# Moving the weight casts and the input copies of a fused decoder layer to other tiles of the pass

## The chip, the cores and the metric

The kernel runs on all 8 cores of one Trainium2 chip, each with the same program on its own share of the sequence; no core waits for another. The metric is device time in microseconds of the slowest core.

## The reference

One decoder layer on x (2, 8192, 1024) in float32: a half-step SwiGLU FFN, a mixer, a second half-step FFN, each between two RMSNorms.

```python
def swiglu(x, w_gu, w_down):
    gate, up = jnp.split(x @ w_gu, 2, axis=-1)
    return (jax.nn.silu(gate) * up) @ w_down

x = x + 0.5 * rms_norm(swiglu(rms_norm(x, ffn1_pre_g), ffn1_w_gu, ffn1_w_down), ffn1_post_g)
y = hybrid_mixer(rms_norm(x, mix_pre_g), w_in, ..., w_o)   # RG-LRU channels || sliding-window attention
x = x + rms_norm(y, mix_post_g)
x = x + 0.5 * rms_norm(swiglu(rms_norm(x, ffn2_pre_g), ffn2_w_gu, ffn2_w_down), ffn2_post_g)
```

D_MODEL is 1024, D_FF 2816, the window 128. The weights come as float32 and are used as bf16.

## The kernel before

**Passes.** A core works through tiles of 512 positions. `NSTEP` is 18: passes 0 and 1 are done together, passes 2 to 17 one by one. A pass s is the FFN of one tile, and beside it, in the same stretch of time, the recurrence of the tile before it, the norms of the next tile and, from pass 11 on, attention. The order of the work is written out by hand. `schedule()` gives each pass 22 gate/up tiles, `("gu", s, j)` at the whole positions 0 to 21, and 8 tiles of the down projection, `("down", s, m)` at 22 to 29. The side work is put between them at the positions in `PLACES[s]`; passes 3 to 10 all use `PLACES[3]`. Every engine walks the one list that results and takes the entries that concern it, in that order.

**Weights on the way to TensorE.** A gate/up tile needs 512 KB of bf16 weights, a down tile two halves of 352 KB, a projection (`lp`, `q`, `k`, `v`, `gp`, `op`) 256 KB. They go through a ring of `NSLOT` = 5 slots of SBUF. SyncE's queue (SP) issues the load of use u + 5 as soon as TensorE has done use u, and TensorE waits for it ahead of the first matmul of the use. In passes 2 to 12 these loads read bf16 copies in DRAM. x tiles of the next pass (`xload`, eight of 256 KB) go through the same queue, as do the saves of the recurrence (`zst`, `hst`, `hs`) from pass 9 on.

**Chunks.** The bf16 copies of `w_in`, `w_o` and of the second FFN's weights are made by casting DMAs from DRAM to DRAM, issued by GpSimd (POOL). `cast_plan()` hands them out, six to a pass from pass 2 on, at tile numbers `slots`: a number n below 22 is gate/up tile n, a larger one is down tile n - 22. There are 56: 18 of `w_in` and `w_o` (256 KB of bf16 written, twice that read), 22 of `wgu2` (512 KB written, 1 MB read), 16 of `wd2` (352 KB written, 704 KB read). So passes 2 to 4 have the small ones, passes 5 to 7 six large ones each, pass 8 four large ones and two of `wd2`, passes 9 and 10 six of `wd2`, pass 11 the last two. In `chunk(s, n)` POOL waits until TensorE has finished the gate half of gate/up tile n (or the first half of the down tile) and issues the DMA.

**Copies.** `xcopy(n, m)` is a plain DRAM to DRAM copy of 256 KB of the last three input tiles into `z_save`, three of them in each of the passes 2 to 9. It has no wait of its own: POOL issues it as soon as it gets there. Only `zg(0)` in pass 12 waits for the last one.

**POOL's order.** In passes 2 to 10 POOL has only chunks and copies, and in pass 10 also `hg(0)` at position 7.26, a gather of saved activations. It waits for `up[10, 21]`, the end of the last gate/up tile, and what POOL has after it waits with it.

Of the kernel before, what the change touches and what calls it, by code (L numbers as in the profile page):

```python
# [61 lines left out]
        21.96, 25.97, 27.67], "ls": [21.05, 23.95, 27.05, 29.85], "hs": [22.4, 28.55, 30.9, 30.9], "yend": [.52],  # L62
        "yn": [.41], "xload": [10.1, 10.82, 12.24, 12.24, 13.27, 14.29, 15.32, 16.94], "hg": [7.26], "xcopy": [8.94,
        22.68, 23.07], "sq f": [15.6, 17.76, 18.92, 20.08, 21.24, 22.5, 23.56, 24.72], "fin f": [25.8], "nr f":
        [24.94, 27.12, 27.86, 29.56]},
    11: {
        "yr": [-0.79, -0.34, -0.34, -0.34, .4, .4, .4, 1.52], "zst": [2.55, 5.79, 9.58, 11.13], "sq mx": [.83, 1.7,
# [227 lines left out]
def cast_plan():  # L295


    chunks = [("w_in", "win", n, 0, 1024) for n in range(4, 14)] + [("w_o", "wo", n, 0, 1024) for n in range(8)]
    chunks += [("w_2", "wgu2", j, 0, 2048) for j in range(NJ)]
    chunks += [("w_2", "wd2", m, h * HJ * 128, HJ * 128) for m in range(8) for h in range(2)]  # L300
    plan = {(0, 4 + 4 * n): [("w_lru", "win", n, 0, 1024)] for n in range(4)}
    slots = (0, 4, 8, 21, 25, 29)
    for n, chunk in enumerate(chunks):
        plan.setdefault((2 + n // 6, slots[n % 6]), []).append(chunk)
    return plan
# [34 lines left out]
def emit(nc, known):  # L340
# [27 lines left out]
    down_turn = {p[1:]: n for n, p in enumerate(p for p in order if p[0] == "down")}  # L368
    down_at = {n: p for p, n in down_turn.items()}
    casts = cast_plan()  # L370
    cast_total = {}
    for chunks in casts.values():
# [1165 lines left out]
```

## Time and profile before

| | us |
|---|---|
| median of 3 runs (2661.31 to 2837.97) | 2810.98 |
| the profiled execution | 2660.73 |
| its span, slowest core (core 0) | 2659.2 |
| spans of the eight cores | 2645.5 to 2659.2 |

| engine | busy us | share |
|---|---|---|
| TensorE (PE) | 2538.3 | 95% |
| VectorE (DVE) | 1543.0 | 58% |
| ScalarE (ACT) | 1443.7 | 54% |
| GpSimd (POOL) | 212.5 | 8% |

The profile is of one execution, of its slowest core. Busy time is that of matmuls; the loading of weights into the array runs beside it. An idle time of an engine comes with what ended it, here written `<-DMA s_ring<-bd`: a load from the bf16 copy `bd` of the down weights into a ring slot. `bgu` is the copy of the gate and up weights, `bwin` of `w_in`.

### The profile page before, as it was taken

What the parts mean: (1) busy time and instruction counts of PE and PEld (TensorE: products, weight loads), DVE (VectorE), ACT (ScalarE), POOL (GpSimd) and SP (SyncE); (2) the same over time, 40 slices, a digit from 0 to 9 for tenths busy, and PEclk for the clock granted to TensorE, in tenths of its full rate; (3) what the DMA queues carried; (4) which work ended last, traced back from release to release, by engine and by line L of the source; (5) the groups of instructions that cost most, each with busy time, mean ns of one, the idle gap of its engine ahead of it and who ended that gap; (6) DMA issues with size and microseconds to landing.
All of it is one profiled execution on the core that took longest, in us unless ns stands there. A gap on an engine that the chain in (4) does not pass through costs nothing.

```text
span 2659.2 us, 41486 instructions; the slowest of 8 cores (2645.5 to 2659.2 us)
## 1 busy us (share of the span) xinstructions
PE 2538.3 (95%) x11880; PEld 1151.6 (43%) x12120; DVE 1543.0 (58%) x2468; ACT 1443.7 (54%) x2421; POOL 212.5 (8%) x262
## 2 busy tenths in 40 slices
PE   6999999999999999999999999999999999899797
PEld 2444444444444444444444444444444444344343
DVE  3430776464656564656565765776855767567352
ACT  3122585546464637373736675785773757557421
POOL 1110000000000000000000000001222322000000
PEclk9999999999999999999999999999999999899898
DMA  9876567676868686768777655645557575364444
GB/s 212 166 149 139 144 162 191 177 187 171 203 171 209 168 214 166 219 169 241 186 241 194 207 185 178 205 152 187 166 165 230 171 241 158 121 203 141 152 153 132
DMA packets 177243, 480.50 MB, mean 181 GB/s; under 512 B 27712, under 2 KB 36032, under 8 KB 173568
## 3 DMA queue, kind: packets, MB, share of 16 engines
q1 hardware_dynamic: 135072, 356.67, 42.9%
q0 software_dynamic: 41952, 121.16, 22.0%
q8 instruction: 107, 1.75, 0.3%
q14 instruction: 112, 0.92, 0.1%
HBM read 454.72 MB, written 93.06 MB: 206 GB/s over the span
## 4 chain that ended last, share of the span: by engine, by line
PE 86%; DVE 4%; DMA 4%; issue 3%; ACT 3%; DVEq 0%; ACTq 0%; SPq 0%; POOLq 0%; POOL 0%
PE ps L602 24%; PE ps L572 24%; PE ps L578 23%; PE ps L558 9%; PE ps L618 2%; DMA s_ring<-bd 2%; PE ps L590 1%; PE ps L633 1%; PE ps L681 1%; PE ps L691 1%; DVE s_y L979 1%; DVE s_hnf L1019 1%; DVE s_X L982 1%; DMA s_ring<-wgu 1%; DVE s_ycat L1127 0%
## 5 line engine op out<-in xcount | busy, mean ns | idle before, releaser
L572 PE MATMUL ps<-s_hnf,s_ring 128*128 128x512 bf16 x3093 | 751.3, 382 | 26.4 <-DVE s_hnf L1019 11.2
L578 PE MATMUL ps<-s_hnf,s_ring 128*128 128x512 bf16 x3109 | 747.1, 381 | 3.1
L602 PE MATMUL ps<-s_act,s_ring 128*128 128x512 bf16 x2936 | 665.1, 380 | 10.0 <-DMA s_ring<-bd 5.5
L740 ACT ACTIVATE s_sg<-ps 128x512 f32<-128x512 f32 x396 | 235.7, 595 | 515.5 <-PE ps L572 489.8
L965 DVE SCALAR_TENSOR_TENSOR s_sg<-s_sg,ps 128x512 f32<-128x512 f32 x396 | 271.1, 685 | 408.7 <-ACT s_sg L740 408.2
L572 PEld LDWEIGHTS ps<-s_hnf,s_ring 128*128 128x128 bf16 x3168 | 307.1, 98 | 401.1 <-issue 47.8
L578 PEld LDWEIGHTS ps<-s_hnf,s_ring 128*128 128x128 bf16 x3168 | 311.2, 98 | 377.1 <-issue 6.7
L602 PEld LDWEIGHTS ps<-s_act,s_ring 128*128 128x128 bf16 x2992 | 291.2, 98 | 362.3 <-issue 17.8
L971 DVE TENSOR_TENSOR s_act<-ps,s_sg 128x512 bf16<-128x512 f32 x374 | 258.6, 691 | 73.3 <-PE ps L578 44.3
L558 PE MATMUL ps<-s_hnm,s_ring 128*128 128x512 bf16 x813 | 194.9, 383 | 6.9 <-DVE s_hnm L1019 3.8
L794 ACT ACTIVATE s_sqn<-s_X 128x512 bf16<-128x512 f32 x256 | 155.3, 624 | 61.8 <-DVE s_X L982 45.4
L749 ACT ACTIVATE s_y<-ps 128x512 f32<-128x512 f32 x136 | 80.3, 591 | 179.3 <-PE ps L602 179.1
L1019 DVE SCALAR_TENSOR_TENSOR s_hnf<-s_X,s_vec,s_rs_n 128x512 bf16<-128x512 f32 x136 | 93.3, 745 | 141.7 <-ACT s_rs_n L810 141.3
L979 DVE SCALAR_TENSOR_TENSOR s_y<-s_y,s_gh,s_rs_y 128x512 f32<-128x512 f32 x136 | 101.2, 744 | 71.7 <-ACT s_rs_y L773 71.7
L558 PEld LDWEIGHTS ps<-s_hnm,s_ring 128*128 128x128 bf16 x832 | 81.4, 98 | 106.5 <-issue 11.7
L816 ACT ACTIVATE s_xl<-ps 128x512 f32<-128x512 f32 x64 | 38.2, 596 | 156.0 <-DVE s_xl L1026 120.5
L618 PE MATMUL ps<-s_sqn,s_ones 128*128 128x512 bf16 x319 | 85.7, 392 | 30.0 <-ACT s_sqn L794 16.0
L740 ACT ACT_TABLE_LOAD x70 | 89.8, 1283 | 33.9 <-PE ps L572 32.9
L1034 DVE SCALAR_TENSOR_TENSOR s_xc<-s_xl,s_vec,s_xc 128x512 f32<-128x512 f32 x128 | 96.0, 750 | 12.1 <-DVE s_xc L1034 0.5
L982 DVE TENSOR_TENSOR s_X<-s_X,s_y 128x512 f32<-128x512 f32 x128 | 88.6, 692 | 14.7 <-DVE s_y L979 1.8
L1072 DVE TENSOR_TENSOR_SCAN s_hseq<-s_a_t,s_hsin,s_i_t 128x512 f32<-128x512 f32 x64 | 82.2, 1284 | 15.7 <-DMA h_save<-s_hseq 7.0
L1019 DVE SCALAR_TENSOR_TENSOR s_hnm<-s_X,s_vec,s_rs_n 128x512 bf16<-128x512 f32 x120 | 83.4, 745 | 10.5 <-ACT s_rs_n L810 10.2
(164 smaller groups left out, 2170.9 us busy)
## 6 DMA issues: line engine op xcount, KB each, us to landing
s_ring<-bgu SPq DMA_DIRECT2D x286, 512.0 KB
s_ring<-bd SPq DMA_DIRECT2D x208, 352.0 KB
s_ring<-bwin SPq DMA_DIRECT2D x114, 256.0 KB
s_X<-xs SPq DMA_DIRECT2D x80, 256.0 KB, 4.4
z_save<-s_X SPq DMA_DIRECT2D x32, 512.0 KB, 5.6
s_ring<-wgu POOLq DMA_DIRECT2D x22, 512.0 KB
bgu<-s_ring SPq DMA_DIRECT2D x22, 512.0 KB, 7.8
bgu<-wgu POOLq DMA_DIRECT2D x22, 512.0 KB, 9.5
```

The source lines that it names most:

```text
L558: ins = pe.matmul(bank[:, 0:rhs.shape[2]], lhsT=slot(key)[:, kk * 128:(kk + 1) * 128], rhs=rhs[:, kk, :], start=(kk == 0), stop=(kk == 7))
L572: ins = pe.matmul(bg[:], lhsT=w[:, kk * 256:kk * 256 + 128], rhs=hnf[s % 2][:, kk, :], start=(kk == 0), stop=(kk == 7))
L578: ins = pe.matmul(bu[:], lhsT=w[:, kk * 256 + 128:kk * 256 + 256], rhs=hnf[s % 2][:, kk, :], start=(kk == 0), stop=(kk == 7))
L602: ins = pe.matmul(bank[:], lhsT=w[:, kk % HJ * 128:(kk % HJ + 1) * 128], rhs=act_of(s, kk), start=(kk == 0), stop=(kk == NJ - 1))
L618: ins = pe.matmul(bank[:], lhsT=ones[:], rhs=sqn[kk][:], start=(kk == 0), stop=(kk == n - 1))
L740: ac.activation(out=sg[n % 2][:], in_=ps[2 * (n % 2)][:], func=AF.Tanh, scale=0.5).then_inc(*S["sig"](s, j))
L794: ac.activation(out=sqn[m][:], in_=src, func=AF.Square).then_inc(*S["osq"](kind, t, m))
L965: ve.scalar_tensor_tensor(out=sg[n][:], in0=sg[n][:], scalar=1.0, in1=ps[2 * n][:], op0=ALU.add, op1=ALU.mult).then_inc(*S["gmul"](s, j))
L971: ve.tensor_tensor(out=act_of(s, j), in0=ps[2 * n + 1][:], in1=sg[n][:], op=ALU.mult).then_inc(*S["act"](s, j))
L979: ve.scalar_tensor_tensor(out=ym, in0=ym, scalar=gh[:, g + m:g + m + 1], in1=rs[:], op0=ALU.mult, op1=ALU.mult).then_inc(*S["ya"](s, m))
L982: ve.tensor_tensor(out=xt, in0=xt, in1=ym, op=ALU.add).then_inc(*S["yb"](s, m))
L1019: ve.scalar_tensor_tensor(out=dst, in0=src, scalar=vec[:, col + kk:col + kk + 1], in1=rs_of(kind)[:], op0=ALU.mult, op1=ALU.mult).then_inc ...
```

## The change

Two things are edited. In `PLACES[3]` the three `xcopy` positions go from 8.94, 22.68 and 23.07 to 2.5, 10.5 and 14.5. In `cast_plan()` the last three of the six tile numbers go from 21, 25, 29 to 12, 16, 20: from the last gate/up tile and the down tiles 3 and 7 to gate/up tiles 12, 16 and 20. Nothing else is changed: the chunks, their order, their waits' kind and the copies are the same, and the lists of the other engines too. `PLACES[2]`, with the copies of pass 2, stays.

```diff
-        "yn": [.41], "xload": [10.1, 10.82, 12.24, 12.24, 13.27, 14.29, 15.32, 16.94], "hg": [7.26], "xcopy": [8.94,
-        22.68, 23.07], "sq f": [15.6, 17.76, 18.92, 20.08, 21.24, 22.5, 23.56, 24.72], "fin f": [25.8], "nr f":
+        "yn": [.41], "xload": [10.1, 10.82, 12.24, 12.24, 13.27, 14.29, 15.32, 16.94], "hg": [7.26], "xcopy": [2.5, 10.5, 14.5], "sq f": [15.6, 17.76, 18.92, 20.08, 21.24, 22.5, 23.56, 24.72], "fin f": [25.8], "nr f":
         [24.94, 27.12, 27.86, 29.56]},
...
     plan = {(0, 4 + 4 * n): [("w_lru", "win", n, 0, 1024)] for n in range(4)}
-    slots = (0, 4, 8, 21, 25, 29)
+    slots = (0, 4, 8, 12, 16, 20)
     for n, chunk in enumerate(chunks):
         plan.setdefault((2 + n // 6, slots[n % 6]), []).append(chunk)
```

## Rows read from the trace of the kernel before

**Rows 1.** Cores view: span, mean granted TensorE clock
```profile
core 0: 2659.2 us, clock 0.985
```

**Rows 2.** The page, busy time of each engine, share of the span, instructions
```profile
PE 2538.3 (95%) x11880; PEld 1151.6 (43%) x12120; DVE 1543.0 (58%) x2468; ACT 1443.7 (54%) x2421; POOL 212.5 (8%) x262
```

**Rows 3.** Waits of TensorE, core 0: line, releaser, total us, times, longest
```profile
PE ps L618 <- ACT s_sqn L794: 16.0, 16, 4.2
...
PE ps L602 <- DMA s_ring<-bd: 5.5, 6, 2.1
...
PE ps L558 <- DMA s_ring<-bwin: 1.0, 1, 1.0
```

**Rows 4.** Waits of TensorE, core 1
```profile
PE ps L602 <- DMA s_ring<-bd: 0.2, 1, 0.2
```

**Rows 5.** Timeline of TensorE, core 0: start, length, what, [idle before]
```profile
766.45 2.32 PE L602 MATMUL ps<-s_act,s_ring 128*128 128x512 bf16 x10 [2.06 <-DMA s_ring<-bd]
...
895.48 2.53 PE L602 MATMUL ps<-s_act,s_ring 128*128 128x512 bf16 x10 [0.94 <-DMA s_ring<-bd]
...
1024.28 2.53 PE L602 MATMUL ps<-s_act,s_ring 128*128 128x512 bf16 x11 [0.58 <-DMA s_ring<-bd]
...
1153.33 2.54 PE L602 MATMUL ps<-s_act,s_ring 128*128 128x512 bf16 x11 [0.84 <-DMA s_ring<-bd]
...
1415.58 2.53 PE L602 MATMUL ps<-s_act,s_ring 128*128 128x512 bf16 x11 [0.91 <-DMA s_ring<-bd]
...
1459.65 1.89 PE L558 MATMUL ps<-s_hnf,s_ring 128*128 128x512 bf16 x8 [1.00 <-DMA s_ring<-bwin]
```

**Rows 6.** Chain that ended last, in order of time: start, length, what
```profile
754.87 11.23 DMA s_ring<-bd
...
1014.26 9.88 DMA s_ring<-bd
```

**Rows 7.** Timeline of POOL: its issues in passes 2, 5 and 10
```profile
391.02 1.58 POOL L1286 DMA_DIRECT2D z_save<-xs  x3
...
753.53 0.55 POOL L1200 DMA_DIRECT2D bgu<-wgu  x1 [51.16 <-PE ps L572]
754.08 1.20 POOL L1286 DMA_DIRECT2D z_save<-xs  x2
...
1400.90 1.02 POOL L1247 DMA_INDIRECT s_hnf<-hn_save,s_table  x1 [67.41 <-PE ps L578]
...
1403.21 1.50 POOL L1200 DMA_DIRECT2D bd<-wd  x2
...
1444.40 0.68 POOL L1200 DMA_DIRECT2D bd<-wd  x1 [22.12 <-PE ps L602]
```

**Rows 8.** DMA issues, count, KB, us to landing: whole run; 714:735; 1444:1445
```profile
bgu<-wgu POOLq DMA_DIRECT2D x22, 512.0 KB, 9.5
...
s_X<-xs SPq DMA_DIRECT2D x8, 256.0 KB, 4.5
...
bd<-wd POOLq DMA_DIRECT2D x1, 352.0 KB, 8.8
```

**Rows 9.** Timeline of SP's queue, two ring loads of pass 5
```profile
733.72 0.33 SPq L1328 DMA_DIRECT2D s_ring<-bgu  x1
...
751.41 0.32 SPq L1328 DMA_DIRECT2D s_ring<-bd  x1
```

**Rows 10.** Timeline of TensorE in pass 5: gate tiles 16 and 19, down tile 0
```profile
729.97 1.67 PE L572 MATMUL ps<-s_hnf,s_ring 128*128 128x512 bf16 x7
...
743.78 1.89 PE L572 MATMUL ps<-s_hnf,s_ring 128*128 128x512 bf16 x8
...
757.10 7.28 PE L602 MATMUL ps<-s_act,s_ring 128*128 128x512 bf16 x33
```

**Rows 11.** Stretches: length, busy of PE to POOL, clock, DMA share, GB/s
```profile
727.00:739.00 12.00, 11.95 (x56) 5.43 (x56) 5.82 (x11) 3.41 (x7) 0.00 (x0) 1.00 0.76 220
...
1402.00:1421.00 19.00, 17.85 (x79) 7.62 (x80) 12.21 (x20) 11.54 (x20) 2.49 (x3) 1.00 1.01 236
```

## The prediction, made before the changed kernel ran

> **What bounds the kernel now.** I read the cores first: core 0 is the slowest, at a mean granted clock of 0.985 [rows 1], so the clock leaves nothing to win. The page puts TensorE at 2538.3 of 2659.2 us [rows 2]; what the change can give is within the other 121 us. TensorE's list of waits says how little of that it reaches: the only waits for ring loads in the passes it touches are 5.5 us in six pieces for the down weights and one of 1.0 us for `w_in` [rows 3]. The largest wait for an engine, 16.0 us for the squares in the norm sums, has no DMA that is moved behind it. On core 1 the same wait for down weights is 0.2 us [rows 4]: that core has almost nothing to gain, and the time is that of the slowest.
>
> Where the pieces lie shows their cause. Four are at 766.45, 895.48, 1024.28 and 1153.33, once each in passes 5, 6, 7 and 8 [rows 5]. In pass 5 POOL issues the chunk behind gate tile 21 at 753.53 and, with no wait between, two copies at 754.08 [rows 7]; SP issues the second half of down tile 1 at 754.87, and it takes 11.23 us; the one in pass 7 takes 9.88 [rows 6]. A 256 KB x load on SP's queue, in a stretch without a chunk, lands in 4.5 us [rows 8]. So a load issued just behind a chunk takes about 10 to 11 us, and it matters only where the ring has less time than that between issue and use.
>
> **What is moved.** Nothing is removed or added: 56 chunks and 24 copies stay. Of the three moved chunks of a pass, the one of gate tile 21 goes to 12, that of down tile 3 to gate tile 16, that of down tile 7 to gate tile 20, in passes 2 to 10. The copies have no wait, so on POOL's list each goes out with the chunk ahead of it: before, one with chunk 8 and two with chunk 21; after, one each with chunks 0, 8 and 12. In pass 2, whose positions are unchanged, the three copies at 391.02 [rows 7] lose the down-tile chunk ahead of them and go out right behind the chunk of gate tile 20. SP's list is the same; its loads only meet other traffic.
>
> **The gain.** The waits of passes 5 to 8 are 2.06 + 0.94 + 0.58 + 0.84 = 4.42 us [rows 5]. Their chunk and copies are gone from there: minus 4.42. The 1.00 us at 1459.65 in pass 11 [rows 5] comes behind the chunk of down tile 7 of pass 10 at 1444.40 [rows 7], which landed after 8.8 us [rows 8]; it is gone too: minus 1.00. The 1.1 us left of the 5.5 (0.91 of it at 1415.58) are in pass 10 and are dealt with below.
>
> **Gate tile 16.** The gate half of that tile starts at 729.97 [rows 10]. The chunk follows the gate half, the ring load follows the up half, 1.3 us later, as 754.87 follows 753.53. So the new chunk goes out near 732.4, and the load at 733.72 [rows 9] stands to it as the late one stood to chunk 21. It brings the weights of gate tile 19, whose first matmul starts at 743.78 [rows 10]: it has 10.1 us, as the short projections between the gate tiles use up slots quickly. With 9.88 to 11.23 us [rows 6] it is between 0.2 early and 1.2 late. For it: no copy goes with this chunk. Against it: 512 KB and not 352 KB, and the x loads share its queue. The chunk and copy of gate tile 12 end only a few us earlier: four gate tiles at 3.46 us (16 matmuls at 7.28/33 us [rows 10]) and a projection of 1.7 put them near 716.8, and with 9.5 us [rows 8], or two more with the copy, they land near 727. I bound the lateness at 0 and 2.5 us and take 1.0, near the upper end of what rows 6 gives, in each of the passes 5 to 8: plus 4.0. Passes 3 and 4 have half-size chunks and get nothing.
>
> **Gate tile 20.** Its chunk goes out near 750.1, and the load at 751.41 [rows 9] is the first half of down tile 1, used 22 matmuls after 757.10, at 761.95 [rows 10]: 10.5 us. The same 9.88 to 11.23 give 0 to 0.7; without copies I take 0.2, four times: plus 0.8.
>
> **Pass 10.** Here the change doesn't do what it says. POOL's gather waits for the last gate tile, 67.41 us in this trace, and goes out at 1400.90; the chunks of tiles 8 and 21 follow at 1403.21 as a pair [rows 7]. After the change four chunks (8, 12, 16, 20) queue behind that gather, and all run in the down projection. From 1402 to 1421 the DMA share is 1.01 and TensorE is busy for 17.85 of 19 us [rows 11]. Two more chunks lengthen this: one took 8.8 us by itself [rows 8], so two add 8 to 18 us, at 1.15/19 idle 0.5 to 1.1 us. If each of the seven down halves in that time came 0.9 late, as the one at 1415.58, it would be 6. A saturated stretch is likelier to be worse when it is longer, so I take 1.5, and the 1.1 us of before stay: plus 1.5.
>
> **Passes 2 and 9.** Three copies and a small chunk near the turn to the down projection, and chunks of 352 KB beside the saves of the recurrence: 0 to 1.5 us each, taken as 0.3 each, as no wait for the ring shows there now: plus 0.6. POOL's own time is hidden: it is busy for 212.5 us [rows 2]. The copies are not needed before pass 12.
>
> **Sum.** 2660.73 - 5.42 + 4.0 + 0.8 + 1.5 + 0.6 = 2662.2, say 2662. This is against the profiled execution (2660.73: its span of 2659.2 and 1.5 around it). The fastest timed run, 2661.31, agrees with it; the median shown, 2810.98, is 5.6% above, and my number is for an execution like the profiled one. Lower bounds alone: 2660.7 - 6.5 = 2654. Upper bounds: 2660.7 - 5.4 + 10 + 2.8 + 6 + 3 = 2677.
>
> **Rivals.**
> *The waits simply go (0.26).* In the gate tiles a ring load beside a chunk may be slowed less than in rows 6, which has two copies with it (twice an x load's 4.5 us is 9.0, under the 10.1). Then only the gain counts: 2654 to 2655. For it: core 1 with 0.2 us. Against it: 9.88 and 11.23 for loads smaller than those of the gate tiles. The Trainium skill ("DMA: Bandwidth & Descriptors", on queues, rings and completion order) says that each DMA engine goes round-robin between its queues by packets, so a load beside one other queue would take at most about twice as long; by that rule this rival is right. The loads of rows 6, at more than twice 4.5 us, don't bear it out fully.
>
> *The middle of the gate tiles fills up (0.20, slower).* In 727 to 739, where chunk 16 is to land, the DMA share is already 0.76 without a chunk, from x and ring loads [rows 11]. If the chunks of tiles 12 and 16 bring it to 1, a backlog is carried from one to the next, and SP's loads, which are in order, fall behind by some 4 us in each of the passes 5 to 8 and 1 to 2 in passes 9 and 10: plus 19. With the 1.5 of pass 10 and the 5.4 gained, about 2676, 2670 to 2690. It decides where the share over gate tiles 12 to 19 reaches 1 for longer than a load's spare time.
>
> *Far worse (0.02).* Over 2% (53 us) needs 13 us a pass in four passes.
>
> **How the numbers follow.** The forecast of an even trade has 0.52, with a range of its own of 2656 to 2669. The range of 2652 to 2678 takes in the first rival and most of the second. 2% is about what a measurement of this kernel tells from no change. Faster by that isn't possible by way of these waits (6.5 us in all): 0.01. Slower: 0.03. Within: 0.96.
>
> **What would show it.** The four idle pieces at the second half of down tile 1 gone in passes 5 to 8; new ones of about 1 us, for `bgu`, ahead of gate tile 19 there; in pass 10 four chunks at once behind the gather, and more pieces for `bd` than two; nothing for `bwin` at the start of pass 11. No new wait at gate tile 19 would make the first rival right, waits of 3 us or more there the second. A change in the waits for other engines would mean a cause that I haven't seen.

## The result

The changed kernel is slower: its time is 1.0077 times that of the kernel before, with a 95% interval of 1.006 to 1.0093, some 20 us. (The chip has a second, slower state of whole dies; ratios leave such runs out, which the medians over all runs, 2684.76 and 2660.64 us, do not.) The lowest time of the changed kernel is 2666.81 us, that of the kernel before 2656.45. Applied to the 2660.73 us of the profiled execution before, the ratio gives 2681. My 2662 and its upper end of 2678 were too low; that the change stays within 2%, to which I gave 0.96, is so.

The profile of the changed kernel that I read is of an execution of 2676.68 us. Cores view (span, granted clock):

```profile
core 1: 2675.1 us, clock 0.984
...
core 4: 2650.7 us, clock 0.986
...
core 6: 2669.5 us, clock 0.987
```

Before, core 0 was the slowest at 2659.2 [rows 1], with the rest down to 2645.5. Here the best cores are within 3 us of where they were and the two slowest are 10 and 16 us past 2659.2: the cost is paid by some cores, and the time is that of the unlucky one. Waits of TensorE on core 1 (total us, times, longest), which answer to [rows 3]:

```profile
PE ps L571 <- DMA s_ring<-bgu: 10.9, 6, 4.2
...
PE ps L601 <- DMA s_ring<-bd: 2.4, 3, 1.4
...
PE ps L557 <- DMA s_ring<-bwin: 1.2, 2, 0.9
```

In [rows 3] there was nothing for `bgu`, the weights of the gate tiles. 14.5 us of waits for the ring on core 1 now stand against 6.5 on core 0 before. (L571, L601 and L557 are L572, L602 and L558 of before; the change took a line out.) Where they are, from TensorE's timeline on core 1, beside [rows 5]:

```profile
736.05 2.65 PE L571 MATMUL ps<-s_hnf,s_ring 128*128 128x512 bf16 x8 [4.22 <-DMA s_ring<-bgu]
738.50 2.86 PE L577 MATMUL ps<-s_hnf,s_ring 128*128 128x512 bf16 x8
...
881.39 1.89 PE L571 MATMUL ps<-s_hnf,s_ring 128*128 128x512 bf16 x8 [2.34 <-DMA s_ring<-bgu]
...
1012.91 3.01 PE L571 MATMUL ps<-s_hnf,s_ring 128*128 128x512 bf16 x8 [2.78 <-DMA s_ring<-bgu]
...
1432.39 2.53 PE L601 MATMUL ps<-s_act,s_ring 128*128 128x512 bf16 x11 [0.62 <-DMA s_ring<-bd]
...
1436.34 2.53 PE L601 MATMUL ps<-s_act,s_ring 128*128 128x512 bf16 x11 [1.41 <-DMA s_ring<-bd]
```

Passes 5 to 8 have no wait for `bd` left on any core, where the ones behind chunk 21 were, and gone is also the one for `bwin` in pass 11. The new ones are in the middle of the gate tiles of passes 5, 6 and 7, with the last at 1432 and 1436 in the down tiles of pass 10. POOL's timeline on core 1 shows what is ahead of both places:

```profile
718.67 0.56 POOL L1199 DMA_DIRECT2D bgu<-wgu  x1 [14.59 <-PE ps L571]
719.34 0.53 POOL L1285 DMA_DIRECT2D z_save<-xs  x1
739.24 0.55 POOL L1199 DMA_DIRECT2D bgu<-wgu  x1 [19.37 <-PE ps L571]
...
1414.77 1.02 POOL L1246 DMA_INDIRECT s_hnf<-hn_save,s_table  x1 [67.41 <-PE ps L577]
...
1417.05 2.86 POOL L1199 DMA_DIRECT2D bd<-wd  x4
```

Chunk 12 and its copy go out at 718.67 and 719.34. SP's queue at that time, core 1:

```profile
719.88 0.33 SPq L1327 DMA_DIRECT2D s_ring<-bgu  x1
720.31 1.57 SPq L1370 DMA_DIRECT2D s_X<-xs  x1
```

The load at 719.88 is the one issued behind gate tile 12; five uses later that is gate tile 16, and TensorE stands still from 731.83 to 736.05 for it: 16.2 us from issue to use. Its length, in the chain of core 1 (start, length):

```profile
719.88 15.93 DMA s_ring<-bgu
```

The same load in SP's queue of the kernel before, core 0, 11.8 us ahead of the start of gate tile 16 at 729.97 [rows 10]:

```profile
718.18 0.33 SPq L1328 DMA_DIRECT2D s_ring<-bgu  x1
```

Chunk 16 hasn't gone out when the wait ends; it follows at 739.24, 3 us after. So this wait, the largest on core 1, is not at the load that I had priced. DMA issues from 716 to 730 on core 1, with the us to landing:

```profile
s_X<-xs SPq DMA_DIRECT2D x6, 256.0 KB, 12.8
...
bgu<-wgu POOLq DMA_DIRECT2D x1, 512.0 KB, 15.0
z_save<-xs POOLq DMA_DIRECT2D x1, 256.0 KB, 16.7
```

The x loads take 12.8 us where they took 4.5 in [rows 8], the chunk 15.0 where the median was 9.5. And the stretches (length, busy of PE to POOL, granted clock, DMA share, GB/s):

```profile
717.00:731.00 14.00, 14.00 (x66) 6.33 (x65) 10.65 (x18) 2.91 (x5) 1.08 (x2) 1.00 0.85 154
731.00:745.00 14.00, 9.78 (x38) 3.98 (x37) 3.93 (x7) 1.20 (x2) 0.55 (x1) 0.88 0.98 229
```

The first of these, gate tiles 12 to 15, in the kernel before, on core 0:

```profile
715.00:729.00 14.00, 13.95 (x66) 6.37 (x65) 10.66 (x17) 2.91 (x5) 0.00 (x0) 1.00 0.72 232
```

With the chunk and its copy the share rises from 0.72 to 0.85, while fewer bytes are moved, 154 GB/s for 232. In the 14 us after that the share is 0.98, where [rows 11] have 0.76. The second row holds one more thing: the granted clock is 0.88 in it. It is taken up below.

### The profile page after: what moved, and what is told of

The parts are those of the page before. It is cut to its first block, busy times and chain, and to the rows that moved or that the text cites. A ratio compares the mean times of both kernels' runs of the same rounds, so it can differ in the third digit from the quotient of the medians.

```text
span 2709.5 us, 41726 instructions; the slowest of 8 cores (2644.8 to 2709.5 us)
## 1 busy us (share of the span) xinstructions
PE 2586.2 (95%) x12120; PEld 1158.5 (43%) x12120; DVE 1544.1 (57%) x2468; ACT 1444.2 (53%) x2421; POOL 213.2 (8%) x262
## 4 chain that ended last, share of the span: by engine, by line
PE 87%; DVE 4%; DMA 4%; ACT 2%; issue 2%; DVEq 0%; SPq 0%; ACTq 0%; POOLq 0%; POOL 0%
PE ps L601 25%; PE ps L571 24%; PE ps L577 23%; PE ps L557 9%; PE ps L617 2%; DMA s_ring<-bgu 1%; PE ps L589 1%; PE ps L632 1%; PE ps L680 1%; DMA s_ring<-bwin 1%; DVE s_y L978 1%; PE ps L690 1%; DVE s_hnf L1018 1%; DMA s_ring<-bd 1%; DVE s_X L981 1%
## 5 line engine op out<-in xcount | busy, mean ns | idle before, releaser
L571 PE MATMUL ps<-s_hnf,s_ring 128*128 128x512 bf16 x3168 | 770.5, 386 | 34.9 <-DMA s_ring<-bgu 14.1
L577 PE MATMUL ps<-s_hnf,s_ring 128*128 128x512 bf16 x3168 | 763.6, 385 | 0.0
L601 PE MATMUL ps<-s_act,s_ring 128*128 128x512 bf16 x2992 | 677.2, 383 | 6.0 <-DMA s_ring<-bd 5.0
L571 PEld LDWEIGHTS ps<-s_hnf,s_ring 128*128 128x128 bf16 x3168 | 308.6, 99 | 425.9 <-issue 97.3
L601 PEld LDWEIGHTS ps<-s_act,s_ring 128*128 128x128 bf16 x2992 | 293.7, 99 | 367.0 <-issue 42.0
L557 PE MATMUL ps<-s_hnm,s_ring 128*128 128x512 bf16 x832 | 197.5, 385 | 11.7 <-DMA s_ring<-bwin 5.8
L557 PEld LDWEIGHTS ps<-s_hnm,s_ring 128*128 128x128 bf16 x832 | 81.5, 99 | 113.8 <-issue 23.4
L1033 DVE SCALAR_TENSOR_TENSOR s_xc<-s_xl,s_vec,s_xc 128x512 f32<-128x512 f32 x128 | 96.1, 751 | 12.1 <-DVE s_xc L1033 0.5
L1018 DVE SCALAR_TENSOR_TENSOR s_hnm<-s_X,s_vec,s_rs_n 128x512 bf16<-128x512 f32 x120 | 83.4, 745 | 10.5 <-ACT s_rs_n L809 10.2
```

Source lines behind the costliest of these rows:

```text
L557: ins = pe.matmul(bank[:, 0:rhs.shape[2]], lhsT=slot(key)[:, kk * 128:(kk + 1) * 128], rhs=rhs[:, kk, :], start=(kk == 0), stop=(kk == 7))
L571: ins = pe.matmul(bg[:], lhsT=w[:, kk * 256:kk * 256 + 128], rhs=hnf[s % 2][:, kk, :], start=(kk == 0), stop=(kk == 7))
L577: ins = pe.matmul(bu[:], lhsT=w[:, kk * 256 + 128:kk * 256 + 256], rhs=hnf[s % 2][:, kk, :], start=(kk == 0), stop=(kk == 7))
L601: ins = pe.matmul(bank[:], lhsT=w[:, kk % HJ * 128:(kk % HJ + 1) * 128], rhs=act_of(s, kk), start=(kk == 0), stop=(kk == NJ - 1))
L1018: ve.scalar_tensor_tensor(out=dst, in0=src, scalar=vec[:, col + kk:col + kk + 1], in1=rs_of(kind)[:], op0=ALU.mult, op1=ALU.mult).then_inc ...
```

## The experiments

Each kernel was run on one chip with the kernel before. Waits for the ring per core are counted as in the timeline rows above, over passes 2 to 11.

**1. The changed kernel once more.**

> The changed kernel once more, for a profile of its undisturbed state. Theory B (backlog): in passes 5 to 8 the DMA engines are saturated from gate tile 12 on, because chunk 12 and its copy meet the x loads; TensorE of the slowest core waits 10 to 20 us in all for loads of bgu and bwin there, and x loads take over 10 us instead of 4.5. Theory P (pass 10): at least half of the 20 us lost to the kernel before is in the down projection of pass 10, in waits for bd. The span should be near 2675 to 2680 us.

This is the profile above. The ring waits of its eight cores are 6.1, 14.5, 11.8, 3.7, 2.2, 12.3, 17.1 and 3.6 us. On core 1, passes 5 to 8 have 11.3 of 14.5 us and pass 10 has 2.4; on no core has pass 10 more than 3.8. Theory B holds in its main point, at the lower end of its range; theory P doesn't get half the loss.

Both profiles hold something that I haven't followed up. Of the cores 0 and 1, 2 and 3, 4 and 5, 6 and 7 one has most of the ring waits and is the longer. Before, cores 0, 3, 5 and 7 have 5.9 to 7.1 us of them at spans of 2653.1 to 2659.2, the other four 0.2 or less at 2645.5 to 2648.3. Now cores 1, 2, 5 and 6 have 11.8 to 17.1 us at 2663.2 to 2675.1, the others 2.2 to 6.1 at 2647.9 to 2654.3. Whether the traffic of one core of a pair slows the loads of the other no run here tests.

**2. The casts alone.**

```diff
-    slots = (0, 4, 8, 21, 25, 29)
+    slots = (0, 4, 8, 12, 16, 20)
```

> Only the tile numbers of the chunks are changed (12, 16, 20); the copies stay at 8.94, 22.68 and 23.07, which now lie behind the chunks 8 and 20. By theory B with the chunks as the cause: +12 to +20 us on the kernel before (ratio 1.005 to 1.008). If the copy beside chunk 12 is what fills the DMA engines, most of the loss is gone: under +8 us. The two copies behind chunk 20 could bring back a wait of about 1 us for bd in passes 5 to 8.

Ratio 1.0024, interval 1.0014 to 1.0035: 6 us. The copies now follow chunk 8 (one) and chunk 20 (two). Waits of its slowest core, core 7:

```profile
PE ps L572 <- DMA s_ring<-bgu: 6.1, 3, 4.5
PE ps L602 <- DMA s_ring<-bd: 5.7, 4, 2.8
```

A single wait of 4.5 us for a gate tile of pass 5 is there without a copy beside chunk 12, but passes 6 to 8 together have 2.1 us on this core. The `bd` waits are 5.2 us in pass 10, and 1.3 to 6.6 there over all cores, more than in run 1. On core 0 one of 2.56 us comes behind chunk 20 with its two copies. Less than a third of the loss comes with the casts alone.

**3. The copies alone.**

```diff
-"xcopy": [8.94, 22.68, 23.07]
+"xcopy": [2.5, 10.5, 14.5]
```

> Only the copies are moved (2.5, 10.5, 14.5); the chunks stay at 0, 4, 8, 21, 25, 29, so that on GpSimd's list one copy follows chunk 0 and two follow chunk 8. Theory B: no chunk meets the x loads, nothing new is late, and chunk 21 goes without its two copies: 0 to -5 us on the kernel before, fewer waits for bd than 5.5 us. If copies near the x loads were the cause: +5 us or more.

Ratio 1.0002, interval 0.9992 to 1.0012. With the old tile numbers the second and third copy both follow chunk 8, ahead of the x loads, so this run does not put a copy beside them. The waits of passes 5 to 8 fall to at most 1.4 us on a core. Neither half of the change costs 20 us: 0 for the copies, 6 for the casts. The rest is the two together: only with both edits does a copy follow chunk 12.

**4. and 9. The gather of pass 10 late.** The changed kernel with one position more:

```diff
-"hg": [7.26]
+"hg": [21.9]
```

> The changed kernel, with the gather of pass 10 put on GpSimd's list behind chunk 20 (position 21.9 for 7.26); it goes out at the same time, as it waits for the last gate tile anyway, but the chunks 8 to 20 of pass 10 go out at their tiles. Theory P: 8 us or more under the changed kernel (ratio to the kernel before 1.004 or less). Theory B: 2 to 3 us under it (1.006 to 1.007), since the waits for bd in pass 10 go and those of passes 5 to 8 stay.

Run 4 has no ratio; its profiled execution had a span of 2681.1 us. From that execution's slowest core, POOL at the end of the gate tiles of pass 10, then the stretch:

```profile
1389.26 0.68 POOL L1199 DMA_DIRECT2D bd<-wd  x1 [14.98 <-PE ps L571]
1404.79 0.68 POOL L1199 DMA_DIRECT2D bd<-wd  x1 [14.85 <-PE ps L571]
```

```profile
1395.00:1420.00 25.00, 25.00 (x118) 11.29 (x117) 11.82 (x21) 7.34 (x13) 0.68 (x1) 1.00 0.94 268
```

The chunks go out at their tiles and TensorE is busy throughout. No core has a ring wait in pass 10, in this profile or in the next.

> The changed kernel with the gather of pass 10 late, once more, since the first time gave no interval; the reference for the next two. Theory B: the loss of passes 5 to 8 stays, +14 to +20 us on the kernel before (1.005 to 1.0075), and no wait for bd in pass 10 on any core. Theory P: 1.004 or less.

Ratio 1.0053, interval 1.0033 to 1.0074. That the burst behind the gather makes the waits of pass 10 is shown, as they go with it. What they cost in time is not fixed well: the intervals of 1.0077 and 1.0053 overlap; the difference of their middles is 6 us, the waits themselves 0 to 3.8 a core. The larger part of the loss stays, in passes 5 to 8 (up to 20 us on a core in the first profile, 12 in the second).

**5, 6 and 7. One chunk moved at a time.** All three have the gather late and the copies at 2.5, 6.5 and 10.5, behind chunks 0, 4 and 8. They differ in `slots`:

```diff
-    slots = (0, 4, 8, 21, 25, 29)
+    slots = (0, 4, 8, 12, 25, 29)   # run 5
+    slots = (0, 4, 8, 16, 25, 29)   # run 6
+    slots = (0, 4, 8, 20, 25, 29)   # run 7
```

> Tile numbers 0, 4, 8, 12, 25, 29: only the chunk of gate tile 21 is moved, to 12. The copies are at 2.5, 6.5 and 10.5 (behind chunks 0, 4 and 8, away from the x loads), the gather of pass 10 behind gate tile 21, as in the next three runs. If the DMA engines fill up by chunk 12 beside the x loads alone: +5 us or more on the kernel before, with waits for bgu and bwin in passes 5 to 8. If it takes a copy or chunk 16 with it, as the run with casts alone (+6 us, most of it in pass 10) suggests: 0 to -4 us, since the waits behind chunk 21 are gone.

> Tile numbers 0, 4, 8, 16, 25, 29: the chunk goes to gate tile 16, where the ring has only 10.1 us between issue and use. My step for gate tile 16 (1 us in each of passes 5 to 8): 0 to +2 us on the kernel before after the gain. If a chunk at 16 does no harm without a backlog from 12: -2 to -5 us and no wait for bgu there.

> Tile numbers 0, 4, 8, 20, 25, 29: the chunk goes one tile forward, behind the x loads, its copies are elsewhere. The waits for bd of passes 5 to 8 (4.4 us in the profile of before) and of pass 10 (1.1 us) go: -3 to -6 us on the kernel before, ratio 0.998 to 0.999. If something else in the down projection makes them: no change.

Ratios 1.0001 (0.9991 to 1.0011), 1.0007 (0.9996 to 1.0018) and 0.9999 (0.9989 to 1.0009). A chunk at 12 alone beside the x loads leaves at most 2.0 us of waits in passes 5 to 8 on a core, one at 16 alone at most 3.6 (0.35 to 2.15 us in a pass that has any, around the 1.0 of my sum), one at 20 none at all. I had expected run 7 to be 3 to 6 us faster, and it is not. It has new waits in pass 9 (up to 2.6 us, and up to 4.4 in run 5, where a copy follows chunk 4 beside the saves of the recurrence) and keeps those at the start of pass 11 (up to 3.0, behind chunk 29).

**8. The three chunks, without the copy beside chunk 12.** As runs 5 to 7, with the changed kernel's `slots = (0, 4, 8, 12, 16, 20)`; against run 9 only the second and third copy are earlier, the third behind chunk 8 and the second behind chunk 4.

> The changed kernel's tile numbers (0, 4, 8, 12, 16, 20) with its copies at 2.5, 6.5 and 10.5 and the gather late: against the changed kernel with the late gather alone, one copy of 256 KB is moved from chunk 12 to chunk 4. Theory of the fill: that copy is what carries the backlog into chunk 16, and the time comes within +3 us of the kernel before, with waits in passes 5 to 8 of 5 us and less on each core. If the two chunks are enough by themselves: +12 us or more.

Ratio 1.0015, interval 1.0004 to 1.0026, against 1.0053 (1.0033 to 1.0074) for run 9: the intervals don't touch. The one copy of 256 KB taken from behind chunk 12 is worth about 10 of the 14 us of run 9. A wait in pass 5 stays, on core 3 of 4.89 us, but behind chunk 16 and no longer ahead of it:

```profile
734.79 0.55 POOL L1199 DMA_DIRECT2D bgu<-wgu  x1 [14.67 <-PE ps L571]
...
747.81 3.51 PE L571 MATMUL ps<-s_hnf,s_ring 128*128 128x512 bf16 x8 [4.89 <-DMA s_ring<-bgu]
```

The stretches of core 3 around it:

```profile
743.00:747.80 4.80, 0.00 (x0) 0.02 (x1) 0.00 (x0) 0.60 (x1) 0.00 (x0) 0.99 0.94 265
748.00:751.00 3.00, 3.00 (x8) 1.06 (x7) 0.00 (x0) 0.00 (x0) 0.00 (x0) 0.50 0.61 222
751.00:755.00 4.00, 4.00 (x19) 1.75 (x18) 1.38 (x2) 1.19 (x3) 0.00 (x0) 0.98 0.27 83
```

After TensorE had stood still, its granted clock was 0.50 (the lower of its two levels, 1.2 GHz), and 8 matmuls took 3.51 us where they take 1.89 before and after: 1.6 us on top of the 4.9.

**10. The x loads late.** As run 9, with the x loads of passes 3 to 10 behind chunk 16:

```diff
-"xload": [10.1, 10.82, 12.24, 12.24, 13.27, 14.29, 15.32, 16.94], "sq f": [15.6, 17.76, 18.92, 20.08, 21.24, 22.5, 23.56, 24.72]
+"xload": [18.2, 18.6, 19.2, 19.6, 20.2, 20.6, 21.2, 21.6], "sq f": [20.5, 21.1, 21.9, 22.3, 22.9, 23.5, 24.1, 24.72]
```

> As the run before, but in passes 3 to 10 the eight x loads go from positions 10.1 to 16.94 to 18.2 to 21.6, and the squares that read them from 15.6 to 24.72 to 20.5 to 24.72. Chunk 12 with its copy and chunk 16 then meet no x load. If the x loads are a needed part of the fill: the waits for bgu and bwin at gate tiles 14 to 19 of passes 5 to 8 fall under 2 us on each core (they are up to 21 us in sum), and some new ones may come behind chunk 20 in the down tiles. If chunks and copy fill it by themselves: they stay above 10 us on the worst core.

Ratio 1.0035 (1.0019 to 1.0052). Over all eight cores and passes 5 to 8, one wait of 0.55 us is left in the gate tiles, though chunk 12 with its copy and chunk 16 are where they were. Stretches of its slowest core, core 1:

```profile
717.00:731.00 14.00, 14.00 (x66) 6.33 (x65) 7.52 (x13) 2.98 (x5) 0.32 (x1) 1.00 0.81 199
731.00:745.00 14.00, 14.00 (x67) 6.37 (x65) 7.31 (x13) 3.39 (x6) 0.22 (x1) 1.00 0.78 203
745.00:757.00 12.00, 12.00 (x58) 5.43 (x56) 7.80 (x13) 9.24 (x13) 0.55 (x1) 1.00 0.93 208
```

A share of 0.78 where it was 0.98. The waits have moved with the x loads: to the down tiles behind chunk 20 (0.2 to 2.4 us each), and to pass 10, where chunk, x loads, save and gather come together. TensorE's timeline of core 1 there:

```profile
1410.72 2.53 PE L601 MATMUL ps<-s_act,s_ring 128*128 128x512 bf16 x11 [3.34 <-DMA s_ring<-bd]
1415.69 4.19 PE L601 MATMUL ps<-s_act,s_ring 128*128 128x512 bf16 x11 [2.44 <-DMA s_ring<-bd]
```

So the x loads are a needed part of the fill, and it is a sum: take away the x loads (run 10), the copy (run 8), or with the copy also one of the chunks 12 and 16 and chunk 20 (runs 5 and 6), and the waits of the gate tiles shrink or go. A chunk taken away with the copy left in place was not run. The time didn't follow in run 10: its interval and that of run 9 overlap, with 3.3 to 5.8 us of new waits in pass 10 on every core. Nor do these runs tell whether the x loads count by their bytes or because they stand between the ring loads in SP's own queue.

**11. The copy behind chunk 16.** As run 9, with the third copy at 18.5 for 14.5.

> As the first of these, but the third copy goes behind chunk 16 (position 18.5) and not behind chunk 12. If what counts is the sum of bytes over gate tiles 12 to 19, the loss stays at 14 us or more. If what counts is the spare time left when chunk 16 comes, it is smaller: between the run with that copy behind chunk 4 (+4 us) and the changed kernel, at +6 to +12 us.

Ratio 1.0023 (1.0011 to 1.0034), 6 us, between runs 8 and 9. The waits of passes 5 to 8 are 2.1 to 8.1 us on a core, those of run 9 2.0 to 12.1. Its interval and that of run 9 touch at the ends (1.0033, 1.0034); it speaks for the spare time left when chunk 16 comes rather than for the sum of bytes alone, and doesn't settle it.

**12. A version meant to beat both.** `slots = (0, 4, 8, 20, 24, 27)`, copies at 2.5, 10.5 and 24.5, gather late.

> A version meant to beat both: tile numbers 0, 4, 8, 20, 24, 27, copies behind chunks 0, 8 and 24 (down tile 2), gather late. It keeps chunk 21's waits away, as the run with 20 alone did, and leaves no chunk close to the start of the next pass. -2 to -6 us on the kernel before (0.9977 to 0.9992). If the copy behind chunk 24 makes loads of the down tiles late, as two copies behind chunk 21 did, there is no gain.

Ratio 1.001, interval 0.9979 to 1.0041: no difference that can be measured. Yet five of eight cores have no ring wait in passes 2 to 11, and the largest sum is 1.4 us. Waits of its slowest core, core 0:

```profile
PE ps L571 <- DMA s_ring<-wgu: 7.6, 1, 7.6
PE ps L571 <- DMA s_ring<-bgu,s_table: 1.8, 1, 1.8
```

These are the first load of the run and a gather of a later pass. The span is 2654.9 us, while core 1 of the same execution, with no wait in those passes either, has 2645.0. The cores differ by up to 10 us for reasons that aren't in these waits: core 0 is 3.0 us behind core 1 at the start of pass 4, 3.4 at that of pass 13 and 9.5 at that of pass 16.

## Why the prediction was wrong

**What bounds the kernel, and the gain.** The reading of [rows 3, 5] holds: the waits behind chunk 21 are caused by that chunk and its copies, and go when it is moved (runs 7 and 12). Its term, minus 5.4 us, was too large as a term of time: runs 7 and 12 take such waits away and gain nothing that can be measured. I had counted a core's waits against the time of the slowest of eight cores, whose other differences are as large.

**Gate tile 16: the step that failed.** I took 1.0 us a pass, at most 2.5. Chunk 16 alone does cost about that (run 6). In the changed kernel the waits of the gate tiles in pass 5 (run 1) are 1.3 to 4.9 us a core, with 2.2 to 4.3 more in pass 6 on four cores. I had priced one load behind one chunk with the 9.88 to 11.23 us of [rows 6], and let chunk 12 and its copy land near 727, before chunk 16 goes out. They landed at 733.6 and 736.0 (15.0 and 16.7 us). The load behind chunk 12, with 11.8 us between issue and use, I didn't price at all; it took 15.93 us, and TensorE waited 4.22 us for it. What the sum needed was the load of all queues over gate tiles 12 to 19: [rows 11] gave 0.76 for a part of it without a chunk. That a chunk and a copy don't fit into the rest, let alone a second chunk, is how I read the share of 0.98; that the x loads and the copy are needed for it is shown by runs 10 and 8. (The 16 matmuls of a gate tile at 7.28/33 us are 3.53 us and not the 3.46 of the prediction, which moves nothing.)

**The clock.** No term had it. Between the first chunks of passes 5 and 6 lie 134.2 us on core 1 of the changed kernel (675.16 to 809.37) and 128.5 on core 1 of before (672.89 to 801.38): 5.7 us longer, with 4.2 us of waits. The 16 matmuls behind the wait took 2.65 and 2.86 us for twice 1.89, 1.7 us more. The waits of passes 5, 6, 7 and 10 sum to 13.8 us there and the passes are 19.0 us longer. Of the 5.2 between, 1.7 come behind this wait and as much behind the one of 2.78 us; where the rest comes from stays open.

**Gate tile 20.** Taken as 0.8 us; there is no wait behind chunk 20 on core 1 of the changed kernel, and none in passes 5 to 8 of run 7. Harmless, as long as no copies follow it (run 2: a wait of 2.56 us) and no x loads go with it (run 10: up to 2.4).

**Pass 10.** As told: four chunks go out at 1417.05 behind the gather and make waits for `bd`. My 2.6 us in all (1.1 and 1.5) stand against 0 to 3.8 a core. Right in kind, about right in size.

**Passes 2 and 9.** Taken as 0.6 us. In run 1 two cores wait in pass 2, for 2.5 and 1.6 us, and none in pass 9.

**The rivals.** The second, that the middle of the gate tiles fills up, is what happened; its 2676 us is the time of the profiled execution and 5 us under the 2681 of the ratio. It had its place right (x loads at a share of 0.76) and its order in part: the backlog began with the load behind chunk 12, ahead of chunk 16. I gave it 0.20, because I held the row of one queue's latency for stronger than the row of the share. The first rival, that the waits simply go, fell. A rule from the Trainium skill stood beside it ("DMA: Bandwidth & Descriptors", queues, rings and completion order: each DMA engine goes round-robin between its queues by packets). That would make an x load take at most twice as long beside one other queue; the trace shows 12.8 us against 4.5. If SP's loads also wait for each other once they fall behind, row and rule can both stand; no run here shows it. The same page ("Issuing engines are not separate DMA queues") says that all DMAs run on the same 16 engines and interleave whoever issued them. The runs agree: though POOL and SP have queues of their own, the waits for SP's ring loads shrank when POOL's copy was taken from the stretch (run 8, at most 5.3 us a core in passes 5 to 8 against 12.1 in run 9), again when chunks 16 and 20 were (run 5, at most 2.0), and all but went in the gate tiles when SP's own x loads were (run 10).

**The range.** 2652 to 2678 ended 3 us short of 2681. Its upper end took the second rival at the middle of its own range.

## What to carry to other kernels

Place a background transfer by the DMA share of the stretch it lands in, from all queues together, and by the spare time of the loads behind it: here the stretch without any chunk was already at 0.72 to 0.76. The share alone doesn't decide: in run 4 TensorE was busy for all of 25 us at a share of 0.94. Price every load between issue and landing of the moved transfer, and what is issued with it for want of a wait of its own; a plain copy of 256 KB behind the chunk was half of the loss or more. And where the time is the slowest of eight cores, a wait of a few us taken from some cores need not show, while one that makes any core later than the slowest does.

## What the runs showed that I had not expected

A wait of TensorE costs more than its length when the clock goes down after it: 4.89 us standing still, then the granted clock at 0.50 in the next 3 us and 3.51 us for 8 matmuls that otherwise take 1.89. After a wait of 2.34 us (at 881.39 above) the 8 matmuls took 1.89. The length of the wait doesn't decide it: run 11, core 5, and run 9, core 7, have

```profile
748.26 1.89 PE L571 MATMUL ps<-s_hnf,s_ring 128*128 128x512 bf16 x8 [3.38 <-DMA s_ring<-bgu]
...
731.93 2.62 PE L571 MATMUL ps<-s_hnf,s_ring 128*128 128x512 bf16 x8 [2.01 <-DMA s_ring<-bgu]
```

with no slower matmul behind 3.38 us of standing still, and a granted clock of 0.59 from 732.5 to 735 behind 2.01.

A chunk and a copy that run from DRAM to DRAM beside x and ring loads lower what is moved: 154 GB/s at a share of 0.85 in the 14 us behind chunk 12, against 232 at 0.72 in the same tiles without them.
